# P of the windowed attention transposed by DMAs instead of TensorE, and the convolution's weight loads quartered and paced

**Profile.** How to read it: one execution, slowest core, us unless ns; L and a number is a source line. 1 busy time by engine, 2 the same in 40 slices (tenths; PEclk the granted TensorE clock), 3 DMA queues, 4 the chain that set the end, 5 groups by cost and what they waited for, 6 DMA issues and landing times.

```text
span 1841.1 us, 29484 instructions; the slowest of 8 cores (1836.3 to 1841.1 us)
## 1 busy us (share of the span) xinstructions
PE 1798.6 (98%) x10384; PEld 944.0 (51%) x10384; DVE 716.6 (39%) x1854; ACT 449.2 (24%) x1124; POOL 164.3 (9%) x191
## 2 busy tenths in 40 slices
PE   6999999999999999999999999999999999999997
PEld 2466654554555545555444444456665555544443
DVE  0000376766666764443212121222222222146666
ACT  0111254555555542111111111111111111003321
POOL 3000000000000000000000000000000000004432
PEclk9999999999999999999999999999999999999999
DMA  9940625302202203322345444536443444576832
GB/s 147 171 71 1 96 41 100 47 11 38 47 1 47 47 1 47 49 35 37 55 77 85 80 69 69 84 65 108 70 67 68 69 70 69 83 192 188 233 129 114
DMA packets 41420, 141.76 MB, mean 77 GB/s; under 512 B 5888, under 2 KB 9472, under 8 KB 38272
## 3 DMA queue, kind: packets, MB, share of 16 engines
q0 software_dynamic: 27440, 97.36, 33.2%
q1 hardware_dynamic: 13840, 42.51, 8.2%
HBM read 218.72 MB, written 22.42 MB: 131 GB/s over the span
## 4 chain that ended last, share of the span: by engine, by line
PE 88%; DMA 3%; DVE 3%; issue 3%; ACT 2%; DVEq 0%; POOL 0%; ACTq 0%; SPq 0%; POOLq 0%
PE ps L449 26%; PE ps L438 20%; PE ps L344 14%; PE ps L457 13%; PE ps L477 11%; DMA QA<-x 2%; PE ps L354 2%; ACT SCR L508 2%; DMA RING<-w 1%; DVE SCR L651 1%; PE ps L398 1%; PE ps L411 1%; PE ps L316 1%; PE ps L371 1%; DVE SCR L696 0%
## 5 line engine op out<-in xcount | busy, mean ns | idle before, releaser
L438 PE MATMUL ps<-XT,RING 128*128 128x512 bf16 (+2 forms) x2560 | 494.2, 347 | 0.0
L449 PE MATMUL ps<-XT,RING 128*128 128x512 bf16 (+2 forms) x2560 | 483.7, 347 | 0.0
L449 PEld LDWEIGHTS ps<-XT,RING 128*128 128x128 bf16 x2560 | 250.5, 98 | 220.1
L438 PEld LDWEIGHTS ps<-XT,RING 128*128 128x128 bf16 x2560 | 241.8, 98 | 208.9 <-issue 11.9
L716 DVE SCALAR_TENSOR_TENSOR SCR<-SCR,ps 128x512 f32<-128x512 f32 (+2 forms) x80 | 48.6, 607 | 481.5 <-PE ps L457 481.5
L775 POOL DMA_DIRECT2D RING<-w x140 | 74.5, 539 | 1267.4 <-PE ps L438 544.4
L508 ACT ACTIVATE SCR<-SCR,nm 128x257 f32<-128x257 f32 (+1 forms) x272 | 133.5, 493 | 169.2 <-DVE nm L636 158.6
L344 PE MATMUL ps<-XT,RING 128*128 128x512 bf16 (+2 forms) x768 | 147.3, 354 | 19.6 <-DMA RING<-w 13.9
L566 ACT ACTIVATE SCR<-ps 128x512 f32<-128x512 f32 (+2 forms) x80 | 42.6, 533 | 426.2 <-PE ps L449 426.2
L457 PE MATMUL ps<-QA,RING 128*128 128x512 bf16 (+2 forms) x640 | 130.7, 347 | 0.0
L457 PE MATMUL ps<-YC,RING 128*128 128x512 bf16 (+2 forms) x640 | 130.7, 347 | 0.0
(11 more groups left out here) (123 smaller groups left out, 1372.0 us busy)
## 6 DMA issues: line engine op xcount, KB each, us to landing
RING<-w POOLq DMA_DIRECT2D x140, 512.0 KB, 6.8
y<-RING SPq DMA_DIRECT2D x16, 1024.0 KB, 5.1
XT<-x SPq DMA_DIRECT2D x17, 512.0 KB, 5.4
YC<-x SPq DMA_DIRECT2D x17, 256.0 KB, 9.6
QA<-x SPq DMA_DIRECT2D x17, 256.0 KB, 9.3
XT<-xt POOLq DMA_DIRECT2D x8, 512.0 KB, 23.5
YC<-w POOLq DMA_DIRECT2D x8, 512.0 KB, 43.0
XT<-wo POOLq DMA_DIRECT2D x2, 2048.0 KB, 28.5
```

Source lines behind the costliest of these rows:

```text
L438: ins = e.matmul(bank(b)[:, 0:w], lhsT=slot(i)[:, kc, :], rhs=xcut(n)[:, kc, :], start=kc == 0, stop=kc == 15)
L449: ins = e.matmul(bank(b)[:, 0:w], lhsT=slot(i)[:, kc, :], rhs=xcut(n)[:, kc, :], start=kc == 0, stop=kc == 15)
```

**Old kernel.**

| | before |
|---|---|
| time, median of 3 runs (lowest to highest) | 2015.56 us (1841.93 to 2133.5) |
| the profiled execution: time, span | 1842.67 us, 1841.1 us |
| span of the cores | 1836.3 to 1841.1 us |
| TensorE busy | 1798.6 us (98%) |
| VectorE, ScalarE, GpSimd busy | 716.6, 449.2, 164.3 us |
| granted clock, mean of a core | 0.997 to 0.998 |
| chain that ended last, TensorE's share | 88% |
| DMA queues' share of 16 engines: GpSimd's, SyncE's | 33.2%, 8.2% |

**Task.**

```python
gb, gc, h, z_c, q, k, v, z_a, gate_c, gate_a = split(x @ w_in)
conv_out, conv_state = short_conv(gc * h, conv_prev, conv_w)      # three taps
y_c = silu(z_c) * gb * conv_out
# attention: window of 128 keys, 16 heads, 4 KV heads, ALiBi, one sink per head
s = q @ k.T * HEAD_DIM ** -0.5 - slopes * delta                   # masked outside the window
m = max(max(s), sink)
p = exp(s - m); denom = sum(p) + exp(sink - m)
o = (p / denom) @ v
y_a = silu(z_a) * o
merged = sigmoid(gate_c) * (y_c @ w_conv_out) + sigmoid(gate_a) * (y_a @ w_attn_out)
y = layer_norm(ALPHA * x + merged @ w_out)
```

**Change tried.** The transposes of P leave TensorE and ScalarE: SyncE issues one transposing DMA per unit, from `Pn` (now two buffers) to `PTs` (now three), and the PV product waits for that DMA. The buffers that no longer fit in the scratch area lie in YC, where the caches move too; two memsets zero `Pn`. The cache copies `ks` and `vs` are issued behind the first nine transposes. The ring's loads 12 to 39 are made in four quarters each, and each quarter waits for a count of convolution parts that TensorE has done.

```diff
 # order of work, before even part g = 2k
-                    w += [("n", unit(k - 1))] if unit(k - 1) else []
+                    w += [("n", unit(k - 1)), ("pt", unit(k - 1))] if unit(k - 1) else []
...
-                else:
-                    w += [("pt", unit(k - 1))] if unit(k - 1) else []
...
+        Pn = [b_.rearrange("p (i s) -> p i s", i=4) for b_ in (SCR[:, 2080:2592].bitcast(BF16), YC[:, 15232:16256])]
+        PTs = [b_.rearrange("p (c s) -> p c s", c=8) for b_ in (SCR[:, 2592:3104].bitcast(BF16), SCR[:, 3104:3616].bitcast(BF16), YC[:, 16256:17280])]
...
+        QUARTERED = range(12, 40)
         def ring_ready(e, i):
-            e.wait_ge(d_w[i % NRING], 16 * (i // NRING + 1))
+            e.wait_ge(d_w[i % NRING], 16 * sum(4 if k in QUARTERED else 1 for k in range(i % NRING, i + 1, NRING)))
 # TensorE
-                elif kind == "pt":
...
-                                ins = e.transpose(bankb(b)[:, c0:c0 + 128], Pn[:, half * 2 + ri, blk * 128:(blk + 1) * 128], identb[:])
-                    ins.then_inc(p_pt, 1)
                 elif kind == "pv":
...
-                    P = PTs[UN[u] % 2]
-                    e.wait_ge(a_pt, ORD[("pt", u)])
+                    P = PTs[UN[u] % 3].rearrange("p (a r b) s -> p a b r s", a=2, r=2)
+                    e.wait_ge(d_pt[UN[u] % 3], 16 * (UN[u] // 3 + 1))
 # ScalarE
-                elif kind == "pt":
...
-                    e.activation(out=P[:, :, b0:2, :], in_=src[:, :, b0:2, :], func=AF.Copy, bias=0.0, scale=1.0).then_inc(a_pt, 1)
 # VectorE, "s" of the first unit
+                        e.memset(Pn[0], 0.0).then_inc(v_neg, 1)
+                        e.wait_ge(p_q, 8 * NCUT)
+                        e.wait_ge(d_ko, 16)
+                        e.memset(Pn[1], 0.0).then_inc(v_neg, 1)
 # VectorE, "n"
-                    if o_ > 1:
-                        e.wait_ge(p_pt, o_ - 1)
+                    if o_ > 2:
+                        e.wait_ge(d_pt[(UN[u] - 2) % 3], 16 * ((UN[u] - 2) // 3 + 1))
 # GpSimd's queue
-            for i in range(8, R_WO + 4):
+            for i in range(8, 12):
+                ring_load(i)
+            for q in range(28 * 4):
+                i, quarter = 12 + q // 4, q % 4
+                if quarter == 0:
+                    _, s, val = RINGLOADS[i - NRING]
+                    e.wait_ge(s, val)
+                e.wait_ge(p_c, 20 * (q // 16 + 1) + (q % 16) * 20 // 16)
+                e.dma_start(out=RING[:, i % NRING, quarter * 512:(quarter + 1) * 512],
+                            in_=w_d[RINGLOADS[i][0]][:, quarter * 512:(quarter + 1) * 512]).then_inc(d_w[i % NRING], 16)
+            for i in range(40, R_WO + 4):
                 ring_load(i)
 # SyncE's queue
-            e.wait_ge(a_pv, 8)
+            def transpose(u):
+                k = UN[u]
+                e.wait_ge(v_n, 4 * (k + 1))
+                if k >= 3:
+                    e.wait_ge(p_pv, k - 2)
+                e.dma_start_transpose(out=PTs[k % 3], in_=Pn[k % 2].rearrange("p i s -> p (i s)")).then_inc(d_pt[k % 3], 16)
+            for u in UNITS[:9]:
+                transpose(u)
             e.dma_start(out=ks_d[:, :, :], in_=ck_d[:, DS:WIN, :]).then_inc(d_keep, 16)
             e.dma_start(out=vs_d[:, :, :], in_=cv_d[:, DS:WIN, :]).then_inc(d_keep, 16)
+            for u in UNITS[9:]:
+                transpose(u)
```

More of the change, by code:

```diff
@@ L117, in build_nc @@
     b_d = din("lnb", [128, D])
-    id_d = din("ident", [128, 128])
     dp_d = din("dprompt", [128, 256])
@@ L144, in build_nc @@
         RING = sb("RING", [128, NRING, 2048], BF16)
-        identb = sb("identb", [128, 128], BF16)
         negd = sb("negd", [128, 256], BF16)
@@ L165, in build_nc @@
         kout = YC[:, 16384:17408].bitcast(F32).rearrange("p (j t) -> p j t", j=2)
[L166 to L169, removed]
+        kcT = YC[:, 4352:8448].rearrange("p (j s t) -> p j s t", j=2, s=NSEQ)
+        vc = YC[:, 8704:12800].rearrange("p (s e) -> p s e", s=NSEQ)
+        qs = YC[:, 13056:14080].rearrange("p (j s r t) -> p j s r t", j=2, s=NSEQ, r=4)
+        qsf = YC[:, 13056:14080].rearrange("p (j c) -> p j c", j=2)
         kT = KV[:, 0:2 * NTOK].rearrange("p (j t) -> p j t", j=2)
@@ L172, in build_nc @@
         tbuf = [SCR[:, 0:1040].rearrange("p (i s) -> p i s", i=4), SCR[:, 1040:2080].rearrange("p (i s) -> p i s", i=4)]
-        Pn = SCR[:, 2080:2592].bitcast(BF16).rearrange("p (i s) -> p i s", i=4)
-        PTs = [SCR[:, 2592 + 512 * i:3104 + 512 * i].bitcast(BF16).rearrange("p (a b s) -> p a b s", a=2, b=2) for i in range(2)]
+        Pn = [b_.rearrange("p (i s) -> p i s", i=4) for b_ in (SCR[:, 2080:2592].bitcast(BF16), YC[:, 15232:16256])]
+        PTs = [b_.rearrange("p (c s) -> p c s", c=8) for b_ in (SCR[:, 2592:3104].bitcast(BF16), SCR[:, 3104:3616].bitcast(BF16), YC[:, 16256:17280])]
         ubuf2 = [SCR[:, 3616 + 514 * i:4130 + 514 * i] for i in range(2)]
@@ L225, in slot @@
             return RING[:, i % NRING, :].rearrange("p (k j) -> p k j", k=16)
-        d_qs = sem("d_qs"); d_const = sem("d_const"); d_id = sem("d_id")
+        d_qs = sem("d_qs"); d_const = sem("d_const"); d_tab = sem("d_tab")
         d_xq = [[sem("d_xq%d_%d" % (n, q)) for q in range(4)] for n in range(2)]
@@ L240, in build_nc @@
         p_e = sem("p_e")
-        p_s = sem("p_s"); p_pt = sem("p_pt"); p_pv = sem("p_pv")
+        p_s = sem("p_s"); d_pt = [sem("d_pt%d" % i) for i in range(3)]; p_pv = sem("p_pv")
         a_k = sem("a_k"); a_v = sem("a_v"); a_q = sem("a_q"); v_q = sem("v_q"); v_ko = sem("v_ko"); v_vo = sem("v_vo")
         v_neg = sem("v_neg"); v_qs = sem("v_qs")
-        v_sk = sem("v_sk"); v_t = sem("v_t"); a_e = sem("a_e"); v_rd = sem("v_rd"); v_n = sem("v_n"); a_pt = sem("a_pt"); a_pv = sem("a_pv")
+        v_sk = sem("v_sk"); v_t = sem("v_t"); a_e = sem("a_e"); v_rd = sem("v_rd"); v_n = sem("v_n"); a_pv = sem("a_pv")
         a_cg = sem("a_cg"); v_cc = sem("v_cc"); v_cu = sem("v_cu"); a_cz = sem("a_cz"); v_t1 = sem("v_t1"); v_s1 = sem("v_s1"); v_s2 = sem("v_s2")
@@ L283, in build_nc @@
                 r_ += 4
-        BS, BPT, BPV = (4, 5), 6, 7
+        BS, BPV = (4, 5), 7
         def unit_lo(u):
@@ L424, in prog_pe @@
                                     c0 = si * 128 + sl * 32
-                                    ins = e.matmul(bank(b)[hs, c0:c0 + 32], lhsT=vc[:, 4 * (2 * h_ + si) + sl, g * 64:(g + 1) * 64], rhs=P[:, half, 0, c0:c0 + 32],
+                                    ins = e.matmul(bank(b)[hs, c0:c0 + 32], lhsT=vc[:, 4 * (2 * h_ + si) + sl, g * 64:(g + 1) * 64], rhs=P[:, half, 0, si, 32 * sl:32 * sl + 32],
                                                    start=False, stop=si == 1 and sl == 3, tile_position=(0, half * 64))
@@ L623, in prog_dve @@
                         e.tensor_scalar(out=nsnks[:], in0=nsnks[:], scalar1=-1.0, scalar2=None, op0=ALU.mult).then_inc(v_neg, 1)
-                        e.wait_ge(v_neg, 2)
-                        e.wait_ge(d_id, 48)
+                        e.memset(Pn[0], 0.0).then_inc(v_neg, 1)
+                        e.wait_ge(p_q, 8 * NCUT)
+                        e.wait_ge(d_ko, 16)
+                        e.memset(Pn[1], 0.0).then_inc(v_neg, 1)
+                        e.wait_ge(v_neg, 4)
+                        e.wait_ge(d_tab, 32)
                     if o_ > 2:
@@ L647, in prog_dve @@
                     e.wait_ge(v_rd, o_)
-                    if o_ > 1:
-                        e.wait_ge(p_pt, o_ - 1)
+                    if o_ > 2:
+                        e.wait_ge(d_pt[(UN[u] - 2) % 3], 16 * ((UN[u] - 2) // 3 + 1))
                     for i in range(4):
-                        e.tensor_scalar(out=Pn[:, i, lo:256], in0=tbuf[k][:, i, lo:256], scalar1=rden[:, k, i:i + 1], scalar2=None,
+                        e.tensor_scalar(out=Pn[UN[u] % 2][:, i, lo:256], in0=tbuf[k][:, i, lo:256], scalar1=rden[:, k, i:i + 1], scalar2=None,
                                         op0=ALU.mult).then_inc(v_n, 1)
@@ L699, in prog_dve @@
                     e.wait_ge(v_s2, o_)
+                    if c == 7 and n == 0:
+                        e.wait_ge(p_pv, len(UNITS))
                     e.scalar_tensor_tensor(out=ycT[:, c, o:o + w], in0=t1b[:, 0:w], scalar=0.5, in1=szb[0][:, 0:w], op0=ALU.mult, op1=ALU.mult).then_inc(v_ce, 1)
@@ L799, in prog_pool @@
                 e.dma_start(out=XT[:, 16 * o:16 * (o + w)], in_=xt_d[:, 16 * o:16 * (o + w)]).then_inc(d_x[n], 16)
-            e.dma_start(out=identb[:], in_=id_d[:, :]).then_inc(d_id, 16)
-            e.dma_start(out=negd[:], in_=dp_d[:, :]).then_inc(d_id, 16)
-            e.dma_start(out=tabs, in_=ds_d.rearrange("p (a s) -> p a s", a=4)).then_inc(d_id, 16)
+            e.dma_start(out=negd[:], in_=dp_d[:, :]).then_inc(d_tab, 16)
+            e.dma_start(out=tabs, in_=ds_d.rearrange("p (a s) -> p a s", a=4)).then_inc(d_tab, 16)
             for i in range(4, 8):
@@ L807, in prog_pool @@
             e.wait_ge(d_ko, 16)
```

(7 more changed lines are left out.)

**Outcome.** The kernel now needs 0.57% more time.

| | before | after |
|---|---|---|
| time, median of 13 runs each (lowest) | 1844.0 us (1839.8) | 1853.05 us (1846.66) |
| ratio, 95% interval | | 1.0057 [1.0042, 1.0073] |
| profiled execution: time, span | 1842.67, 1841.1 us | 1851.48, 1849.7 us |
| span of the cores | 1836.3 to 1841.1 us | 1831.8 to 1849.7 us |
| TensorE, ScalarE busy | 1798.6, 449.2 us | 1780.0, 388.8 us |

The change makes the kernel 0.6% slower. (In some executions of every kernel here one die runs at a lower clock and the time goes up to 2203 us; this explains the first median of 2015.56, and the ratios leave such executions out.) TensorE is busy 18.6 us less and ScalarE 60.4 us less, and yet the stage on the slowest core is 14.2 us longer. One correction to the reading of the kernel: the list puts the items `s` and `pv` behind an even part, not ahead of it, and `pt` before the change behind an odd one.

The account below looks back on a forecast made before the run. The prediction took TensorE to bound the convolution stage: 1842.7 us, less 35 for removed transposing matmuls and old waits, plus 5 for one wait behind the cache copies, gave 1812 us (1.7% gain), range 1798 to 1885.

Parts of the forecast that it names:

- TensorE bounds the stage, so whatever is taken out of its stream comes off the end: Convolution stage: TensorE runs blocks of 16 matmuls without idling, so removing 528 identity matmuls saves 33 us, plus 2.
- The stall at the cache copies: SyncE's queue: unit 9's transpose stands behind cache copies of 17.4 and 25.6 us; TensorE may wait some 5 us, once.
- The size of the gain: Convolution stage: a full transpose costs TensorE 0.50 us; 64 units of eight and four of four matmuls make 33 us.
- The transposes' own time: SyncE's queue: each of 68 transposes of 256 KB might take 4 to 8 us, fitting some 16 us at full width.
- TensorE never waited for a quartered load: Convolution's ring loads: made in quarters, they still arrive before their part, at no cost.
- The rival that the transposes are too slow all along: Convolution stage: transposes of 8 us or more make TensorE wait in each unit, about 1910 us; slower by over 2% 0.23.

**Why the prediction was wrong.**

The forecast was 1812 us, 1.7% faster, and the kernel came out 0.57% slower, 1853 us against 1844. The main cause of the outcome is that TensorE was relieved where other things set the pace, and got new waits on the way. Of 34 us that left its stream (29 of transposing matmuls, 5 of old waits), 24 came back as waits for VectorE and ScalarE and as half clock, and two transposes that landed late cost 21 us more: with these two stalls removed the kernel took 1832 us.

- **"TensorE bounds the stage, so whatever is taken out of its stream comes off the end": the step that failed.** It holds in the wide cuts and not in those of 384 and 256 columns, where VectorE's reductions keep the same distance before and after (16.92 and 16.83 us from the first to the fourth of four units). A channel block shrank from 72.6 to about 71.8 us, not by 4.4. The 98% busy share hid this, since before the change TensorE was just about as slow as VectorE there; the sign of it was that its old waits for VectorE, 5.1 us, were seven waits of 0.3 to 1.0 us, one at the narrow end of a block. With five operations of VectorE's convolution work cut to 32 columns in the last three cuts, the same change (with its stalls removed) took 1809 us, 24 us less than the kernel before lightened in the same way (1833).
- **The clock was not in the sum.** In nearly every block the waits of 2.1 us for VectorE and 0.7 us for ScalarE were followed by 3.4 us at 1.2 GHz; waits of 0.7 us, as before the change, by none. Filling the 2.1 us with nine unused matmuls brought the clock back to 0.998 and the kernel, with the stalls removed, from 1832 to 1823 us.
- **The stall at the cache copies** was foreseen at some 5 us. It was 3.3 to 9.0 us by core, on five of the eight cores with half clock behind it; moving the copies to the end of the stage gave 9 us, and brought the kernel level with the one before (ratio 1.0007).
- **The stall of the first transpose was missed**: one late transpose was counted, and there were two. Beside 4 MB of cache and weight loads it landed after 28.3 us, and TensorE waited up to 12.4 us. With the first ring loads paced as well, and the copies out of the transposes' way, the kernel ran at 1832 us, ratio 0.9936. Most cores lose less, but the metric takes the slowest: the spans were 1831.8 to 1849.7 us.
- **The size of the gain** was taken as 0.50 us a transpose, from about 3.4 us for 16 matmuls; two parts and their unit measure 8.12 us before and 7.68 after, 0.44 each, so 29 us in all and not 33.
- **The transposes' own time**, put at 4 to 8 us, was 3.1 to 3.3 us in the median, and TensorE never waited for a quartered load in the changed kernel, as foreseen. The rival that the transposes are too slow all along, at 1910 us, did not occur.

The measured 1853 us lies inside the forecast's range of 1798 to 1885 us, but by luck: its upper part stood there for transposes that are slow in every unit, and not for what happened.

The sum with what was measured on the slowest core, for the kernel without the two stalls: 29 us of matmuls and 5 us of old waits off the stage, 12.4 us of waits for VectorE, 3 us more for ScalarE and some 8.5 us of half clock (five stretches of 3.41 us at half speed) on it: about 10 us net, where the stage shrank by 12.0 us (564.7 to 552.7). The two stalls, 20.9 us of waiting and part of 20.5 us at half clock, then turn it into a loss.

**What to carry to other kernels.**

A busy share of 98% does not say that the engine sets the pace everywhere: look at the narrowest column blocks, where the other engines' fixed work per item is the same and TensorE's is smallest, and count the gain only where TensorE is the last to be ready. Work taken off TensorE can come back twice, as idle time and as a lower clock after it. When a DMA becomes part of a short dependency, list every bulk transfer that is in flight beside it or ahead of it in its queue, from the stage's first item on; the slowest core pays for the worst meeting.

**What the runs showed of the hardware that was not expected.**

- A 256 KB transpose from SBUF to SBUF (128 x 1024 bf16) lands in about 3.1 us when the queues are calm, and the stage's first in 28.3 us beside 4 MB of loads from another queue. The Trainium skill's "Advanced Engine Details and Errata", section "X-Bar Transpose (TRN2)", expects 350 to 400 GB/s; 262,144 bytes in 3.1 us from issue to landing are 85 GB/s, latency included. For one transpose of this size the measurement decides; no run here measures a steady rate.
- Two short idle stretches of TensorE close together (2.1 and 0.7 us) were followed by 3.41 us at half clock in nearly every block of the changed kernel, while single waits of 0.7 us in the convolution stage never were.
- Nine matmuls that nobody reads, put into each of these waits of 2.1 us, made the kernel without the two stalls about 9 us faster.
